# Two gate units moved from the filler of the mixer stage to the half-size products, rotation products and their loads moved within a head

## The chip, the cores and the metric

The kernel runs on one core of one Trainium2 chip. The time is the device time of one execution in microseconds (us); the value quoted is the median of three runs. A profiled execution gives a trace, whose span runs from the first to the last instruction; that execution has its own time, a little longer than its span.

## The reference, cut to what matters

Two sequences (256 and 512 tokens, together T = 768) pass through two layers of the same shape. Each layer projects the normalised tokens with one wide matrix, mixes them with a gated linear scan (HGRN2) and with differential attention, gates and adds the two branches, and goes through a convolutional feed-forward part and a gated embedding part. All is f32.

```
h = rms_norm(x, norm_mix_pre[l])
z = h @ w_in[l]                       # 1024 -> 6144 columns
q_h, f_fw, f_bw, i_h, g_h, q_d, k_d, v_d, gate_a, gate_b = split(z)
a = hgrn2_mixer(q_h, f_fw, f_bw, i_h, g_h, ...)     # 4 heads of 128, forwards and backwards
b = diff_attention(q_d, k_d, v_d, ..., cos, sin)    # 4 heads of 2 x 64
m = sigmoid(gate_a) * (a @ w_branch_a[l]) + sigmoid(gate_b) * (b @ w_branch_b[l])
x = x + rms_norm(m @ w_out[l], ...)                 # then conv_ffn and the gated embedding
```

The rotation (rope) inside the attention is `x * cos + concat(-x2, x1) * sin` on queries and keys.

## The kernel before, in words

Every f32 product is made of three passes over a high and a low part of each operand (`PASSES`), so each weight tile is loaded to `raw`, its high part is copied by ScalarE (`high`, line 2278, tile `whi`) and its low part is made by VectorE (`low`, line 1480, tile `wlo`).

The input projection `w_in` is cut into 24 units of 256 output columns (`IN_UNITS`): four "token" units (one for each head, its two value inputs, tokens in rows), twelve head units (three for each head) and eight gate units (written `(None, u)`). They are worked on in this order, and in three manners:

- units 0 and 1 (tokens of heads 0 and 1): whole, while the norm is still being made;
- units `I0` = 2 to `I1` - 1 = 13 (all twelve head units): by **half-size products**. The 1024 x 256 weight and the 1024 x 768 activations are each cut in 2 x 2 quarters, and seven products of quarter operands with sums of quarters take the place of eight (Strassen's scheme in Winograd's form). `in_quarters` issues 7 x 4 x 3 = 84 matmuls of 384 columns for each unit (line 1115), with ScalarE and VectorE forming the sums and copying the results;
- unit 14 (token unit of head 2) whole, and units `DENSE` = 15 to 23 whole too, but as **filler**: `project` cuts a unit in eight parts of 12 matmuls of 384 columns (line 1051; token units have parts of 24 or 12 matmuls of 256 columns, line 1034), and `mixers` puts the parts between the steps of the mixing of the four heads.

The mixing of a head runs in one order written out by hand for each engine. It has seven levels of the scan (`LEVELS`, k = 0 to 6) with one block of queries of the attention in each of the first six. On TensorE a level is: scores of block k + 1 (line 1004), the level's own products (line 946), the turned weights of block k (line 1014), the filler of the slot, the values of block k (line 1023). On VectorE: keys of the level, maximum of block k + 1 (line 1684), queries of the level (line 1641), `copy_level`, the weights of the block, then the low part of a filler's weight if the slot has a split. On ScalarE: copying out a finished half unit, the output of block k - 1 (line 2543), merged keys (line 2352), exponentials (line 2368), the copy of turned weights (line 2554), the high part of a weight if the slot has a split, and in the slots written there the loads for the next head (`load_qf`, `load_qk`) and its `silu`. After level 6 comes a tail: near products, slot T0, far products (line 970), turning of the attention's output (line 990), slot T1, the scan's output (lines 981 and 983), slot T2, the next head's diagonal and first scores (lines 917 and 1004), slot T3, turning of the scan's output, slot T4.

`SLOTS` says for each head how many filler parts go to each place: first `PRE`, then levels 0 to 6, then T0 to T4. Parts are numbered through all heads. The part with number 3 modulo 8 is where the next unit is split in high and low (`side_splits`); each part with number 3 modulo 4 ends a half unit, which ScalarE copies out of PSUM one slot later (`side_halves`, `side_out`); the next part waits for that copy, since both halves use banks 6 and 7.

The rotation of the next head's queries and keys (`att_rope`, three VectorE instructions over 1536 elements: `cqk`, `sqk`, `radd`) stands in the tail between `gla_keys` and `gla_output`. Its operands are loaded by `load_qk`, five DMAs issued by ScalarE after level 5.

## Time and profile before

| what | value |
|---|---|
| median of three runs | 2536.53 us (2536.14 to 2541.53) |
| profiled execution | 2538.45 us, its span 2536.5 us |
| TensorE busy | 2470.2 us, 97% of the span |
| VectorE busy | 1863.6 us, 73% |
| ScalarE busy | 1265.8 us, 50% |
| mean granted TensorE clock | 0.991 of full |

The busy time of TensorE is summed over overlapping, modelled ends, so 97% does not mean that it works at its peak. A granted clock of 1.00 is 2.4 GHz, one of 0.50 is 1.2 GHz. The two layers run the same program one after the other; in layer 0 the half-size products run from 59 to 235 us and the mixer stage from 247 to 544 us, in layer 1 the same stages from 1318 to 1493 us and from 1506 to 1804 us.

### The profile page before, as it was taken

The numbers are of one execution on the slowest core, as the hardware profiler recorded it, in microseconds if no ns is written. First come the engines' busy times: TensorE is split into PE (matmuls) and PEld (weight loads), VectorE is DVE, ScalarE is ACT, GpSimd is POOL, SyncE is SP. The second block draws the span as 40 slices with busy tenths as digits, with TensorE's granted clock in tenths as the row PEclk, the third lists the DMA queues.
The fourth block names the chain that finished last, engine by engine and source line by source line (L and its number), as shares of the span: only waits on it lengthen the run. The fifth ranks groups of instructions, "written<-read, shape, count | busy, mean of one in ns | idle before, by whom it ended". The sixth has DMA issues, their size and how long they took to land.

```text
span 2536.5 us, 41347 instructions
## 1 busy us (share of the span) xinstructions
PE 2470.2 (97%) x16634; PEld 2281.4 (90%) x16634; DVE 1863.6 (73%) x2579; ACT 1265.8 (50%) x1914; POOL 174.9 (7%) x236
## 2 busy tenths in 40 slices
PE   9999999899999999999999998999999999999998
PEld 9999888798899999888899998888888999997886
DVE  6666777765689899978575567777547889998784
ACT  4445554543445555456444445554434565564563
POOL 0001000100200000003110011000002000000031
PEclk9999999999999999999999999999999999999999
DMA  5454343244313233833234643342443233337421
GB/s 170 130 175 150 114 128 125 93 157 169 113 53 102 74 92 113 301 112 122 85 124 126 179 133 121 122 134 84 167 166 100 69 86 88 101 126 272 150 93 58
DMA packets 290269, 321.67 MB, mean 127 GB/s; under 512 B 10144, under 2 KB 223904, under 8 KB 290080
## 3 DMA queue, kind: packets, MB, share of 16 engines
q1 hardware_dynamic: 212192, 161.95, 21.3%
q10 hardware_dynamic: 77888, 157.10, 17.8%
q8 instruction: 132, 2.16, 0.4%
q14 instruction: 57, 0.47, 0.1%
HBM read 253.73 MB, written 65.27 MB: 126 GB/s over the span
## 4 chain that ended last, share of the span: by engine, by line
PE 87%; DVE 6%; ACT 3%; issue 2%; ACTq 1%; POOL 0%; DMA 0%; SPq 0%; POOLq 0%; DVEq 0%
PE ps L828 21%; PE ps L1115 14%; PE ps L1296 12%; PE ps L1051 9%; PE ps L786 5%; PE ps L1034 5%; PE ps L1402 4%; PE ps L1236 3%; PE ps L800 3%; PE ps L1262 2%; PE ps L1004 2%; PE ps L1382 1%; PE ps L886 1%; PE ps L1023 1%; PE ps L946 1%
## 5 line engine op out<-in xcount | busy, mean ns | idle before, releaser
L828 PE MATMUL ps<-hT_hi,whi 128*128 128x384 f32 x608 | 204.2, 336 | 1.0 <-ACT U L2910 0.6
L828 PE MATMUL ps<-hT_hi,wlo 128*128 128x384 f32 x608 | 203.3, 334 | 0.0
L828 PE MATMUL ps<-hT_lo,whi 128*128 128x384 f32 x608 | 203.3, 334 | 0.0
L1980 DVE TENSOR_TENSOR wlo<-raw,whi 128x1024 fp32r<-128x1024 f32 (+1 forms) x154 | 165.3, 1073 | 41.9 <-ACT whi L2895 41.9
L2910 ACT ACTIVATE U<-ps 128x384 f32<-128x384 f32 x152 | 74.7, 492 | 218.3 <-PE ps L828 218.3
L1296 PE MATMUL ps<-whi,PH_hi 128*128 128x512 f32 x456 | 179.3, 393 | 3.5 <-DVE PH_lo L1870 2.2
L1296 PE MATMUL ps<-whi,PH_lo 128*128 128x512 f32 x456 | 177.8, 390 | 0.0
L1296 PE MATMUL ps<-wlo,PH_hi 128*128 128x512 f32 x456 | 177.6, 389 | 0.0
L1480 DVE TENSOR_TENSOR wlo<-raw,whi 128x2048 fp32r<-128x2048 f32 x53 | 121.5, 2293 | 69.9 <-ACT whi L2278 69.9
L1051 PE MATMUL ps<-hT_hi,whi 128*128 128x384 f32 x512 | 142.5, 360 | 27.6 <-ACT hn L2386 18.6
L1584 DVE TENSOR_TENSOR wlo<-raw,whi 128x1024 fp32r<-128x1024 f32 (+1 forms) x98 | 102.8, 1069 | 77.2 <-ACT whi L2433 77.1
L828 PE MATMUL ps<-S_hi,whi 128*128 128x384 f32 x456 | 152.6, 335 | 0.0
L828 PE MATMUL ps<-S_lo,whi 128*128 128x384 f32 x456 | 152.5, 334 | 0.0
L828 PE MATMUL ps<-S_hi,wlo 128*128 128x384 f32 x456 | 152.5, 334 | 0.0
L2895 ACT ACTIVATE whi<-raw 128x1024 fp32r<-128x1024 f32 (+1 forms) x154 | 143.8, 934 | 5.1 <-DVE raw L1970 3.4
L1051 PE MATMUL ps<-hT_hi,wlo 128*128 128x384 f32 x512 | 135.6, 347 | 0.0
L1051 PE MATMUL ps<-hT_lo,whi 128*128 128x384 f32 x512 | 134.7, 345 | 0.0
L2827 ACT ACTIVATE PH_hi<-prod 128x768 fp32r<-128x768 f32 (+1 forms) x82 | 65.2, 797 | 136.7 <-PE ps L1296 130.9
L1115 PE MATMUL ps<-IS_hi,whi 128*128 128x384 f32 x384 | 128.7, 335 | 0.0
L1115 PE MATMUL ps<-IS_lo,whi 128*128 128x384 f32 x384 | 128.4, 334 | 0.0
L1115 PE MATMUL ps<-IS_hi,wlo 128*128 128x384 f32 x384 | 128.4, 334 | 0.0
L2278 ACT ACTIVATE whi<-raw 128x2048 fp32r<-128x2048 f32 x53 | 101.4, 1914 | 52.4 <-PE ps L800 18.0
(317 smaller groups left out, 7082.1 us busy)
## 6 DMA issues: line engine op xcount, KB each, us to landing
raw<-w_up_dram SPq DMA_DIRECT2D x88, 512.0 KB
raw<-w_in_dram SPq DMA_DIRECT2D x64, 512.0 KB
raw<-w_down_dram SPq DMA_DIRECT2D x60, 512.0 KB, 4.6
raw<-w_in_dram SPq DMA_DIRECT2D x16, 1024.0 KB
zT<-gst ACTq DMA_DIRECT2D x40, 384.0 KB, 2.6
GT<-zT ACTq DMA_DIRECT2D x16, 768.0 KB, 5.6
pD<-CG ACTq DMA_DIRECT2D x26, 384.0 KB, 2.3
zT<-hn ACTq DMA_DIRECT2D x48, 192.0 KB, 2.0
```

The lines of the kernel that those rows point to most:

```text
L786: ins = mm(ps[:, bank, 0:tn], W[b][:, s, w0:w0 + P], rhs[a][:, k, t0:t0 + tn], start=(i == 0), stop=(i == n - 1))
L828: ins = mm(ps[:, 4 * (j % 2) + bank, 0:TH], quarter(L, W[y], j, (w,))[:, 0, k * P:(k + 1) * P], sum_operand(a, x, k), start=(opens and k = ...
L1034: ins = mm(o, hT[x][:, k, t * P:(t + 1) * P], view(W[y][:], w[3] * ISLOTS + k * P, [[1024, 2], [1, P]]), start=(k == 0 and i == 0), stop=( ...
L1051: ins = mm(ps[:, bank, c0:c0 + TH], W[y][:, w[3], w0:w0 + P], hT[x][:, k, th * TH:(th + 1) * TH], start=(k == 0 and i == 0), stop=(k == KD ...
L1115: ins = mm(ps[:, 4 * (e % 2) + bank, 0:TH], in_quarter(L, W[y], e, (w,))[:, 0, k * P:(k + 1) * P], in_operand(a, x, k), start=(opens and k ...
L1296: ins = mm(ps[:, FIRST_BANK[q] + t, :], ph_slot(a, n)[:, k, t * P:(t + 1) * P], view(W[b][:], ring_at(L, n) + k * 512, [[1, 512]]), start= ...
L1402: ins = mm(ps[:, t, :], gate_tokens(a, 4 * u + k, t), W[b][:, w[3], k * 512:(k + 1) * 512], start=(u == 0 and k == 0 and q == 0), stop=(u ...
L1480: v.tensor_tensor(wlo[:, g, :], raw[:, s, :], whi[:, g, :].bitcast(F32), ALU.subtract)\
L1584: v.tensor_tensor(in_quarter(L, wlo, e, names), in_raw(e, names), in_quarter(L, whi, e, names).bitcast(F32), ALU.subtract)\
L1980: v.tensor_tensor(quarter(L, wlo, j, names), raw_quarter(j, names), quarter(L, whi, j, names).bitcast(F32), ALU.subtract)\
L2278: a(whi[:, g, :], raw[:, s, :], ACT.Copy).then_inc(w_hi, 1)
L2895: a(quarter(L, whi, j, names), raw_quarter(j, names), ACT.Copy)\
```

## The change

1. Two gate units, `(None, 0)` and `(None, 4)`, are worked on right behind the twelve head units and in the same manner, so fourteen units go by half-size products; their weights are loaded in two DMAs of 128 columns each instead of one of 256.
2. The filler has seven units instead of nine: 56 parts instead of 72 in each layer. `SLOTS` gives 14 parts to each head instead of 18, differently spread.
3. The rotation's three instructions are taken apart: `cqk` stands in level 6 between the level's keys and its queries, `sqk` behind the reduction that follows level 6, `radd` stays where all three stood.
4. `load_qk` is issued in level 4, ahead of that slot's split, instead of in level 5.
5. A split that falls on level 5 is made in T0 on both engines; VectorE's low parts of T0 and T1 come behind `gla_output` and the next head's first maximum instead of ahead of them.
6. The gates' first two blocks are awaited by name (`head_unit(None, NH)`) instead of by position.

```diff
-IN_UNITS = [(0, TOKEN_U), (1, TOKEN_U)] + [(h, u) for h in range(NH) for u in range(3)] + [(2, TOKEN_U), (3, TOKEN_U)]\
-    + [(None, u) for u in range(2 * NH)]
+IN_UNITS = [(0, TOKEN_U), (1, TOKEN_U)] + [(h, u) for h in range(NH) for u in range(3)] + [(None, 0), (None, NH)]\
+    + [(2, TOKEN_U), (3, TOKEN_U)] + [(None, u) for u in range(2 * NH) if u % NH]
-I0, I1 = 2, 14
-DENSE = 15
+I0, I1 = 2, 16
+DENSE = 17
-SLOTS = ((0, 2, 2, 2, 2, 2, 1, 1, 1, 0, 2, 1, 2), (0, 2, 2, 2, 2, 2, 1, 1, 1, 0, 1, 2, 2)) * 2
+SLOTS = ((0, 2, 2, 1, 1, 2, 1, 1, 1, 0, 1, 1, 1), (0, 2, 2, 2, 1, 1, 2, 1, 1, 0, 1, 1, 0),
+         (0, 2, 2, 1, 1, 2, 1, 1, 1, 0, 1, 1, 1), (0, 2, 2, 2, 1, 1, 2, 1, 1, 0, 1, 0, 1))
...
-    return [j + 1 for j, p in side_parts(h, s) if p == 3]
+    own = [j + 1 for j, p in side_parts(h, s) if p == 3 and s != NL - 1]
+    return [j + 1 for j, p in side_parts(h, NL - 1) if p == 3] + own if s == TAIL else own
...
-                    if h is None:
+                    if h is None and I0 <= j < I1:
+                        load(unit(L, j), [rows(w_in, L, 0, KD, 8 * HW + u * 256 + b * P, P) for b in range(2)])
+                    elif h is None:
...
@@ vector engine, level k of a head
                     if k + 1 < NT:
                         att_max(it, k + 1)
+                    if following and k == NL - 1:
+                        att_rope(it + 1, L, "cqk")
                     level_up_queries(it, k)
@@ vector engine, tail of a head
                 v.tensor_reduce(st_t[:, 0, :], SQ2, AX_X, ALU.add).then_inc(*A_dve.step("ss"))
+                if following:
+                    att_rope(it + 1, L, "sqk")
                 far_up(it)
...
-                    att_rope(it + 1, L)
-                side(TAIL)
-                side(TAIL + 1)
+                    att_rope(it + 1, L, "radd")
                 gla_output(it)
                 if following:
                     att_max(it + 1, 0)
+                side(TAIL)
+                side(TAIL + 1)
                 side(TAIL + 2)
@@ scalar engine, level k of a head
+                    if following and k == 4:
+                        load_qk(L, h + 1)
                     side(1 + k)
                     if following and k == 2:
                         load_qf(L, h + 1)
-                    if following and k == 5:
-                        load_qk(L, h + 1)
...
-                    unit_stored(L, N_IN - NH)
+                    unit_stored(L, head_unit(None, NH))
```

## Rows read from the trace of the kernel before

**Rows 1.** The page: busy time of engines, and the shares of the last chain.

```profile
PE 2470.2 (97%) x16634; PEld 2281.4 (90%) x16634; DVE 1863.6 (73%) x2579; ACT 1265.8 (50%) x1914; POOL 174.9 (7%) x236
PE 87%; DVE 6%; ACT 3%; issue 2%; ACTq 1%; POOL 0%; DMA 0%; SPq 0%; POOLq 0%; DVEq 0%
```

**Rows 2.** Windows of layer 0: length, busy time of each engine, granted clock, DMA.

```profile
59.00:235.00 176.00, 176.00 (x1022) 175.94 (x1021) 104.80 (x157) 78.30 (x118) 0.00 (x0) 1.00 0.47 143
247.00:320.00 73.00, 66.33 (x830) 60.62 (x830) 53.96 (x75) 39.81 (x68) 6.54 (x6) 0.95 0.38 120
320.00:396.00 76.00, 69.85 (x748) 62.09 (x737) 58.11 (x91) 42.67 (x72) 10.79 (x18) 0.96 0.36 116
396.00:472.00 76.00, 70.19 (x752) 63.58 (x751) 54.40 (x82) 40.06 (x66) 7.38 (x11) 0.98 0.37 116
472.00:545.00 73.00, 70.30 (x708) 64.74 (x709) 49.41 (x77) 32.11 (x59) 5.21 (x4) 0.98 0.40 138
```

**Rows 3.** The last chain in order of time: start, length, what.

```profile
64.23 170.56 PE ps L1115 x984
439.18 2.11 PE ps L1051 x12
450.85 3.86 PE ps L1051 x12
```

**Rows 4.** Timeline of TensorE, layer 0: idle time before an instruction in brackets.

```profile
303.67 1.01 PE L1051 MATMUL ps<-hT_hi,whi 128*128 128x384 f32 x2 [5.85 <-ACT hn L2386]
378.58 1.63 PE L970 MATMUL ps<-QP,KS 128*128 128x256 f32 x4 [2.28 <-ACT AX L2571]
391.35 0.62 PE L917 MATMUL ps<-Qb,KM 128*32 128x32 f32 x48 [2.75 <-DVE AX L1669]
450.85 1.01 PE L1051 MATMUL ps<-hT_hi,whi 128*128 128x384 f32 x2 [4.21 <-ACT gst L2386]
473.27 0.61 PE L1051 MATMUL ps<-hT_hi,whi 128*128 128x384 f32 x2 [2.08 <-ACT hn L2386]
```

**Rows 5.** Timeline of head 1, level 3, all engines, to level 4's scores.

```profile
348.98 1.13 PE L1004 MATMUL ps<-QK 64*128 64x512 f32 x4
350.15 1.23 DVE L1684 TENSOR_REDUCE mx<-ps 128x2 f32<-128x1024 f32 x1 [2.06 <-PE ps L1004]
351.61 0.69 ACT L2368 ACTIVATE PR<-ps,nb 128x512 f32<-128x512 f32 x1 [1.43 <-DVE nb L1686]
352.95 0.60 ACT L2554 ACTIVATE At<-ps 128x512 f32<-128x512 f32 x1
355.25 1.05 PE L1023 MATMUL ps<-vD,At 128*128 128x128 f32 x8
356.24 1.13 PE L1004 MATMUL ps<-QK 64*128 64x512 f32 x4
```

**Rows 6.** Timeline of head 1, level 4: the split of a filler's weight.

```profile
360.69 1.92 ACT L2278 ACTIVATE whi<-raw 128x2048 fp32r<-128x2048 f32 x1
362.64 2.29 DVE L1480 TENSOR_TENSOR wlo<-raw,whi 128x2048 fp32r<-128x2048 f32 x1 [0.92 <-ACT whi L2278]
```

**Rows 7.** ScalarE's issue of the rotation's loads, and the DMA view's landing time.

```profile
366.80 2.56 ACTq L2490 DMA_DIRECT2D QKs<-zT  x4
QKs<-zT ACTq DMA_DIRECT2D x32, 192.0 KB, 6.5
```

**Rows 8.** Timeline of VectorE and ScalarE in head 1's tail.

```profile
388.57 1.76 DVE L1679 TENSOR_TENSOR QK<-QK,QKs 128x1536 f32<-128x1536 f32 x1
390.25 0.95 DVE L1669 COPY AX<-ps 128x768 f32<-128x768 f32 x1
378.15 0.38 ACT L2571 ACTIVATE AX<-ps 128x256 f32<-128x256 f32 x1
```

**Rows 9.** Timeline of VectorE, head 2 to head 3, a split in T3.

```profile
472.55 2.29 DVE L1480 TENSOR_TENSOR wlo<-raw,whi 128x2048 fp32r<-128x2048 f32 x1 [1.90 <-ACT whi L2278]
474.76 1.02 DVE L1754 TENSOR_TENSOR AX<-ps,gT 128x512 f32<-128x512 f32 x2
```

**Rows 10.** Window behind the wait of 2.08 us, columns as in rows 2.

```profile
476.00:478.00 2.00, 2.00 (x8) 2.00 (x7) 1.46 (x3) 0.48 (x1) 0.00 (x0) 0.50 0.87 257
```

More of the change, by code:

```diff
@@ L1670, in gla_output, with att_rope @@
                 v.tensor_reduce(st_g[:, 0, :], SQ1[:], AX_X, ALU.add).then_inc(*G_out.step("ss"))
-            def att_rope(it, L):
+            def att_rope(it, L, n):
                 A = A_rope
-                dve.wait_ge(s_qk, it * 80 + 80)
-                dve.wait_ge(s_wr, L * 80 + 16)
-                for src, tab, n in ((QK, 0, "cqk"), (QKs, T, "sqk")):
+                if n == "cqk":
+                    dve.wait_ge(s_qk, it * 80 + 80)
+                    dve.wait_ge(s_wr, L * 80 + 16)
+                if n == "radd":
+                    done(A, it, "sqk")
+                    v.tensor_tensor(QK[:], QK[:], QKs[:], ALU.add).then_inc(*A.step("radd"))
+                else:
+                    src, tab = (QK, 0) if n == "cqk" else (QKs, T)
                     v.tensor_tensor(src[:], src[:], view(rope[:], tab, [[0, 2], [1, T]]), ALU.mult).then_inc(*A.step(n))
-                done(A, it, "sqk")
-                v.tensor_tensor(QK[:], QK[:], QKs[:], ALU.add).then_inc(*A.step("radd"))
             def att_max(it, n):
@@ L1801, in _ @@
                         low(unit(L, I1))
-                        att_rope(L * NH, L)
+                        for n in ("cqk", "sqk", "radd"):
+                            att_rope(L * NH, L, n)
                     in_sum(L, e, "c22")
```

## The prediction

> **What bounds the kernel now.** I read the page first: TensorE is busy 97% of the span and holds 87% of the chain that ended last, VectorE 6%, ScalarE 3% [rows 1]. So a change is worth what it takes from TensorE's own work, unless it opens or closes waits. The windows by stage show where waits are: none in the half-size products (176.0 of 176.0 us busy, VectorE at 104.8), but in the mixer stage the four windows hold 66.33 + 69.85 + 70.19 + 70.30 = 276.7 us of work in 298 us [rows 2]. 21.3 us of each layer's mixer stage are idle, about one in fourteen. TensorE's timeline then says what ended the idle time: ScalarE's copy of a half unit (5.85, 4.21, 2.08 us), ScalarE's copy ahead of the second far product (2.28), VectorE's output copy behind the rotation (2.75) [rows 4]; the remaining 4.1 us are many short ones. And the waits cost more than their length. After 4.21 us of waiting, 12 filler matmuls take 3.86 us where they take 2.11 elsewhere [rows 3], and behind the wait of 2.08 us the granted clock is 0.50, 1.2 GHz [rows 10]. I count four such spells in the stage (behind 5.85, 2.75, 4.21 and 2.08 us), each some 1.8 us dearer than full speed, 7.2 us. What a layer's mixer stage now loses is thus 21.3 + 7.2 = 28.5 us.
>
> **The work moved.** 84 matmuls at 170.56 / 984 = 173.3 ns make a unit by half-size products 14.56 us [rows 3]; two more are 29.1 us. 16 filler parts at about 2.09 us (2.11 in the row with its change-over [rows 3], 12 x 173.3 ns = 2.08) leave: 33.3 us. Net -4.2 us a layer, -8.4 us in all. The added ScalarE and VectorE work of the two units (78.30 / 12 = 6.5 and 104.80 / 12 = 8.7 us each) lies beside 14.56 us of TensorE, as it does for the other twelve [rows 2]; two 128-column loads in place of one are what the twelve do already. I cost both at nothing. With that cover gone they would cost at most the same 6.5 or 8.7 us each, but nothing in that stage is near.
>
> **What the short levels cost.** Take a level of attention on the long sequence. From the start of its scores to the end of the copy of turned weights is 353.55 - 348.98 = 4.6 us, and the values after it take 356.24 - 355.25 = 1.0, so no level is shorter than 5.6 us, whatever filler is left [rows 5]. With two parts it is 356.24 - 348.98 = 7.26 us; with one it would be 5.2 by TensorE's work, so a level with one part waits 0.4 us. Head 0 is worse: its parts there are of the token unit's half tiles, 12 matmuls of 256 columns, which by columns are 2.08 x 2/3 = 1.4 us, so its levels 2 and 3 wait 1.0 us each. Heads 1 to 3 have two such levels each.
>
> **What splits cost.** The high part starts 4.5 us after a level's scores and takes 1.92, the low part another 2.29 [rows 6], so the next level's keys and maximum start near 8.7 to 9.6 us after the scores. Behind a level of 7.26 us that is covered if the next is also long; head 1's level 3 has one part and follows a split in level 2, and its values come at 13.1 instead of 11.5 us: 1.6 us of waiting. In head 2 the split falls in level 4, and there `load_qk` is now issued ahead of it: 0.38 us and 2.56 us of ScalarE's queue [rows 7]. Queued behind it are the high part, the copy of half unit 35, the merged keys and the turned weights of block 5; TensorE waits for the copy (1.5 us) and again for the last of them (1.8). In head 0 the same loads stand ahead of a copy that part 8 waits for: 0.5 us; in head 1 the `silu` before part 24's copy: 0.3.
>
> **The rotation.** `cqk` and `sqk` take about 1.75 us each (the two before the row of 388.57 are of its size [rows 8]), and leave the stretch in which TensorE waited 2.75 us [rows 4]: that wait goes. `cqk` now stands ahead of level 6's queries, and near products wait for these. Its data land 6.5 us after each issue [rows 7], the last some 8 us after the first; the load leaves ScalarE about 6 us before `cqk` is reached, or more. Head 0 pays about 1.2 us there, heads 1 and 2 nothing, since level 5 of head 1 is long and head 2's is late anyway. `sqk` delays the far products by its 1.7 us; so far they waited until 378.5 us for ScalarE's copy [rows 4, 8], so most lies under that; I take 0.9 (head 0), 0.2 and 1.5 (with what ScalarE adds in head 2). ScalarE is free earlier, since `load_qk` no longer precedes `silu`: the wait of 2.28 goes, and the copies behind level 6 that made 5.85 and 4.21 no longer fall there, since part 11 is now in T2 and part 39 too.
>
> **The tails with less filler.** Head 0 has a split in T2, and the low part (2.29) stands ahead of the scan's output scaling: the turning waits 2.0 us. Head 1 has it in T3, and no filler in T4. The kernel before has the same order behind head 2: low part 472.55 to 474.8, then the product with the gate until about 475.7 [rows 9], and level 0 of the next head waits for that product. The two parts of T4 covered it; now TensorE is done turning and scoring near 471.8 on that clock, and waits 3.9 us. Head 3 has nothing in T3: from the end of T2's part to the scaled output is 3.4 us. Other short ones (head 1: 0.8 and 0.4, head 2: 1.0) I add as they come.
>
> **The sum.** New idle time in a layer: head 0 1.0 + 1.0 + 0.5 + 1.2 + 0.9 + 2.0 + 0.5 of short ones = 7.1; head 1 1.6 + 0.4 + 0.3 + 0.2 + 0.8 + 3.9 = 7.2; head 2 0.4 + 0.4 + 3.3 + 1.5 + 1.0 = 6.6; head 3 0.4 + 0.4 + 3.4 = 4.2. Together 25.1 us. To it come spells at 1.2 GHz: behind the 3.9 and the 3.4 surely, 3.6 us; behind the 2.0 (head 0) and the 3.3 in two pieces (head 2) I count one of two, 1.8. New loss 30.5 us against 28.5: +2.0. With -4.2 of work that is -2.2 us a layer, -4.4 in both. The profiled execution, 2538.45 us at a span of 2536.5, would come to about 2534 at a span of 2532; the median of the runs stands at 2536.5, so 2532.1.
>
> The Trainium skill (TensorE: Matmul & The Clock Gate, HAM oscillation) says that a stream of matmuls broken by waits falls back to half rate and pays for it at each break, and so speaks against thinning the filler. By that rule alone all four new waits would be followed by such a spell, the forecast's 5.4 us becoming 7.2 in a layer and the time 2535.7; the trace agrees as far as 0.50 behind 2.08 us of waiting goes.
>
> **Rivals.** (1) *The waits close more than I think.* Before's 28.5 us vanish nearly wholly, and the new short levels and tails cost only 22 to 25 us with their slow spells, because engines out of step re-align. Then -4.2 - 5 = about -9 a layer at best; I put it at -12 in all, 2524. For it: five named waits make up 17.2 of 21.3 us, and all have their cause removed. Against: each of the new ones follows from an order that is fixed in the program. (2) *The head is bound by its chain.* The mechanism is ScalarE's queue in level 4: if the loads wait there, or each of the three following heads pays the 3.3 us I gave to head 2 alone, and each such stall is followed by 1.8 us at 1.2 GHz, a layer has 2 x (3.3 + 1.8) = 10 us more; with half of that hidden by the parts around it, it is +5 a layer, and the time 2542. It decides once the extra idle exceeds 2.2 us a layer. For it: landing 6.5 us after issue and `cqk` now waits with queries, `copy_level` and near products queued behind it. Against: in head 1 TensorE has two parts in level 5. (3) *The change moves nothing*: loss grows by just the 4.2 us of work that went, 2536.5.
>
> **How the numbers follow.** Forecast (own range 2528 to 2536, loss within 2 us a layer of mine) 0.45; rival 1 0.25; rival 2 0.17; rival 3 0.13. The measurement can tell about 0.2%, 5.1 us, from no change. The forecast at -4.4 lies on its edge: 0.2 of its 0.45 are beyond. Faster 0.2 + 0.25 = 0.45; slower 0.17 and a little of rival 3, 0.18; within 0.37. The range leaves out the far halves of rivals 1 and 2: 2523 to 2541.
>
> **What the profile of the changed kernel would show.** Half-size products for 204 to 206 us at clock 1.00, with 14.56 us a unit; mixer stage 267 instead of 298 us. Idle time ended by line 2386 gone behind level 6; TensorE waiting some 4 us for line 1754's product at the start of head 2, some 3 us ahead of the last turning; levels with one part 5.6 us long; ScalarE's high part of head 2 behind the loads. The forecast is wrong if VectorE waits for the rotation's data by more than 2 us, or if more than four slow spells a layer are seen, or fewer than two.

## The result, and the profile after

The changed kernel takes 2544.64 us (median of eight runs, 2539.67 to 2547.38), the kernel before on the same chip 2538.48 us (eight runs, 2536.14 to 2541.53). The ratio is 1.0023, with a 95% interval of 1.0012 to 1.0034: slower by 6.2 us, where 4.4 us less had been forecast. It lies above the range of 2523 to 2541. The profiled execution took 2543.24 us at a span of 2541.4, 4.9 us more than the span before.

The page, with the busy times and the shares of the last chain, answers to [rows 1]:

```profile
span 2541.4 us, 41383 instructions
PE 2467.2 (97%) x16586; PEld 2272.0 (89%) x16586; DVE 1891.6 (74%) x2619; ACT 1279.1 (50%) x1938; POOL 196.9 (8%) x236
PE 81%; DVE 9%; ACT 3%; issue 3%; DMA 2%; POOL 1%; ACTq 1%; SPq 0%; POOLq 0%; DVEq 0%
```

TensorE has lost 6 points of the chain, and VectorE, the DMAs and GpSimd have them. GpSimd's busy time rose from 174.9 to 196.9 us with the same 236 instructions, which nothing in the diff asks for. That is the first hint of what was overlooked.

The windows of layer 0 answer to [rows 2], columns as there:

```profile
63.00:264.00 201.00, 201.00 (x1165) 200.97 (x1164) 117.96 (x175) 87.48 (x130) 0.00 (x0) 1.00 0.47 144
276.00:345.00 69.00, 61.44 (x800) 53.96 (x800) 53.97 (x76) 41.97 (x70) 11.27 (x9) 0.97 0.36 106
345.00:411.00 66.00, 61.81 (x698) 54.44 (x697) 55.62 (x83) 36.20 (x64) 11.91 (x11) 0.97 0.40 129
411.00:477.00 66.00, 57.54 (x671) 49.48 (x671) 54.87 (x81) 38.31 (x66) 10.75 (x12) 0.97 0.40 123
477.00:547.00 70.00, 64.14 (x662) 57.92 (x663) 47.71 (x83) 32.02 (x60) 7.13 (x10) 0.95 0.37 127
```

(From left to right: the window, its length, busy time of TensorE's matmuls, its weight loads, VectorE, ScalarE and GpSimd, the granted clock, the DMA share and GB/s.) The half-size products are as forecast: no idle time, clock 1.00. Their row in the last chain against [rows 3] (start, length, what) is

```profile
63.86 199.68 PE ps L1119 x1152
```

199.68 / 1152 is again 173.3 ns, and 199.68 - 170.56 = 29.1 us are added. The other side of the sum failed. The four windows of the mixer stage are 271 us long together, where 267 had been forecast. Here a head runs from the scores of its level 0 to those of the next head's level 0, and head 3 to the first product behind it. The four heads took 75.46 + 74.46 + 75.93 + 65.19 = 291.0 us before and take 69.05 + 63.10 + 69.55 + 63.30 = 265.0 now. The stage gave back 26.0 us in layer 0, where the filler that left was 33.3, and head 3 ends at 547.12 instead of 544.41 us, 2.7 us later. In layer 1 the heads gave back more: 292.0 us before and 264.0 now, 28.0. Added up over both layers, with the pieces between the stages, this profile is 4.9 us longer; the 6.2 us between the medians are of other executions too, so no sum over one trace has to meet them.

TensorE's timeline of layer 0 has the waits that are left, idle time in brackets, against [rows 4]:

```profile
325.59 1.65 PE L961 MATMUL ps<-QP,KS 128*128 128x128 f32 x12 [2.21 <-DVE QP L1645]
342.09 0.87 PE L921 MATMUL ps<-Qb,KM 128*32 128x32 f32 x48 [2.82 <-DVE AX L1673]
376.97 1.16 PE L1027 MATMUL ps<-vD,At 128*128 128x128 f32 x8 [1.28 <-ACT At L2566]
408.59 0.62 PE L921 MATMUL ps<-Qb,KM 128*32 128x32 f32 x48 [2.65 <-DVE AX L1673]
418.01 0.72 PE L950 MATMUL ps<-QP,KM 128*32 128x32 f32 x48 [3.04 <-DVE AX L1765]
474.83 0.87 PE L921 MATMUL ps<-Qb,KM 128*32 128x32 f32 x48 [2.82 <-DVE AX L1673]
542.80 1.54 PE L994 MATMUL ps<-ident,AX 128*128 128x128 f32 x6 [5.23 <-DVE AX L1758]
```

These seven are 20.1 of 25.8 us of idle time in the four heads (before: 20.95). Two things are to be seen. ScalarE's copies of half units, which ended the long waits before, are gone; six of the seven are now ended by VectorE. And the wait at the diagonal of the next head, which the forecast struck out, stands in all three heads that have a next one. Before, only head 1 had it (2.75 us). Layer 1 repeats the list but for one line: its three waits at the diagonal are 2.81, 2.54 and 2.81 us, and the wait of 2.21 at the near products is not there.

Windows of 2 us behind three of them show TensorE's clock at 0.50, 1.2 GHz, as [rows 10] did:

```profile
344.00:346.00 2.00, 2.00 (x8) 1.96 (x7) 1.80 (x3) 1.99 (x4) 1.92 (x3) 0.50 0.00 0
476.00:478.00 2.00, 2.00 (x8) 1.35 (x7) 1.06 (x4) 1.97 (x3) 1.90 (x3) 0.50 0.01 4
544.00:546.00 2.00, 2.00 (x8) 2.00 (x7) 1.97 (x4) 0.85 (x1) 0.00 (x0) 0.50 0.79 258
```

Read microsecond by microsecond, the clock was low at work behind the waits of 2.82 (342 to 348 us), 2.65, 2.82 (475 to 481) and 5.23 us. Busy time times missing clock comes to 9.4 us in the heads of layer 0, and to 8.6 by the same reading before, where I had counted four spells of 1.8 = 7.2 us. There were five in each layer before: the one left out stands behind the wait of 2.28 us (380 to 382 us at 0.50), and the one behind 5.85 is longer than the others (301 to 307 at 0.50).

The loss of layer 0 in this stage, idle time and low clock together:

| us | idle | low clock | together | four heads |
|---|---|---|---|---|
| before, forecast's reading | 21.3 | 7.2 | 28.5 | |
| before, this reading | 20.95 | 8.6 | 29.5 | 291.0 |
| after, forecast | 25.1 | 5.4 | 30.5 | |
| after, measured | 25.8 | 9.4 | 35.2 | 265.0 |

In layer 1, read as the heads' length less TensorE's busy time, idle time went from 21.8 to 25.0 us, and the low clock from 9.1 to 9.3. There the changed kernel has five spells at the low clock, behind the waits of 2.81, 2.54, 3.05, 2.81 and 5.23 us.

**Where the diagonal's wait comes from.** VectorE and GpSimd in the tail of head 0, timeline (selected rows):

```profile
322.91 1.76 DVE L1686 TENSOR_TENSOR QK<-QK,rope 128x1536 f32<-128x1536 f32 x1 [3.47 <-DMA QKs<-zT]
324.58 0.95 DVE L1645 TENSOR_TENSOR QP<-QP,TOT 128x768 f32<-128x768 f32 x1
327.21 1.75 DVE L1686 TENSOR_TENSOR QKs<-QKs,rope 128x1536 f32<-128x1536 f32 x1
327.50 1.54 POOL L2205 TENSOR_SCALAR st_t<-st_t 128x6 f32<-128x6 f32 x1 [49.24 <-DVE st_t L1737]
329.12 1.38 POOL L2207 TENSOR_TENSOR st_t<-st_t,half_neg 128x6 f32<-128x6 f32 x1
330.53 1.66 DVE L1743 SCALAR_TENSOR_TENSOR O<-O,st_t,sl_row 128x128 f32<-128x128 f32 x6 [0.89 <-POOL st_t L2207]
333.46 2.83 POOL L2235 TENSOR_TENSOR TOT<-F 128x768 f32<-128x768 f32 x1 [2.96 <-DVE F L1611]
333.82 1.15 DVE L1621 TENSOR_SCALAR KS<-FZ,lbtab 128x768 f32<-128x768 f32 x2
335.00 2.10 DVE L1623 TENSOR_TENSOR KM<-KS 128x768 f32<-128x768 f32 x1
336.37 1.42 POOL L2235 TENSOR_TENSOR TOT<-TOT 128x384 f32<-128x384 f32 x1
337.03 2.38 DVE L1625 TENSOR_TENSOR QP<-Qb,F 128x1536 f32<-128x1536 f32 x1
339.33 1.75 DVE L1683 TENSOR_TENSOR QK<-QK,QKs 128x1536 f32<-128x1536 f32 x1
341.00 0.94 DVE L1673 COPY AX<-ps 128x768 f32<-128x768 f32 x1
```

First `cqk` waits 3.47 us for the last of the loads; behind it stand level 6's queries and with them the near products. Then the tail. A tiny GpSimd step on 128 x 6 elements takes 1.54 us beside `sqk`. `KM` and `QP`, beside GpSimd's first two totals, take 2.10 and 2.38 us. In the kernel before (the rows are of head 1's tail) the step took 0.20, `KM` 0.96 and `QP` 1.75:

```profile
374.64 0.20 POOL L2193 TENSOR_SCALAR st_t<-st_t 128x6 f32<-128x6 f32 x1 [50.61 <-DVE st_t L1728]
380.32 2.22 DVE L1617 TENSOR_SCALAR KS<-FZ,lbtab 128x768 f32<-128x768 f32 x2 [0.62 <-PE ps L970]
382.57 0.96 DVE L1619 TENSOR_TENSOR KM<-KS 128x768 f32<-128x768 f32 x1
383.45 1.75 DVE L1621 TENSOR_TENSOR QP<-Qb,F 128x1536 f32<-128x1536 f32 x1
```

From the start of the head's reduction `ss` to the end of the diagonal's copy, VectorE took 391.20 - 373.49 = 17.7 us in head 1 before and takes 15.6 there now, as in head 0 (341.94 - 326.36). Only `cqk` has left that stretch; `sqk` moved within it. TensorE's own way through the tail became shorter as well: by the wait of 2.28 in head 1, by one part of filler (2.1 us) and the wait of 5.85 in head 0, where there had been no such wait at the diagonal. Both arrive earlier, and the wait stays in head 1 and is new in heads 0 and 2.

### The profile page after: what moved, and what is told of

Read it like the earlier page. It is cut to its first block, busy times and chain, and to the rows that moved or that the text cites. A ratio compares the mean times of both kernels' runs of the same rounds, so it can differ in the third digit from the quotient of the medians.

```text
span 2541.4 us, 41383 instructions
## 1 busy us (share of the span) xinstructions
PE 2467.2 (97%) x16586; PEld 2272.0 (89%) x16586; DVE 1891.6 (74%) x2619; ACT 1279.1 (50%) x1938; POOL 196.9 (8%) x236
## 4 chain that ended last, share of the span: by engine, by line
PE 81%; DVE 9%; ACT 3%; issue 3%; DMA 2%; POOL 1%; ACTq 1%; SPq 0%; POOLq 0%; DVEq 0%
PE ps L832 21%; PE ps L1119 16%; PE ps L1300 10%; PE ps L790 5%; PE ps L1406 4%; PE ps L1055 4%; PE ps L1038 4%; PE ps L1240 3%; PE ps L804 3%; PE ps L1266 2%; PE ps L1008 1%; PE ps L1386 1%; PE ps L890 1%; PE ps L1027 1%; DVE mx L1691 1%
## 5 line engine op out<-in xcount | busy, mean ns | idle before, releaser
L832 PE MATMUL ps<-hT_hi,whi 128*128 128x384 f32 x608 | 204.1, 336 | 0.9 <-ACT U L2922 0.5
L832 PE MATMUL ps<-hT_lo,whi 128*128 128x384 f32 x608 | 203.2, 334 | 0.0
L832 PE MATMUL ps<-hT_hi,wlo 128*128 128x384 f32 x608 | 203.1, 334 | 0.0
L1992 DVE TENSOR_TENSOR wlo<-raw,whi 128x1024 fp32r<-128x1024 f32 (+1 forms) x154 | 165.3, 1074 | 41.9 <-ACT whi L2907 41.9
L1588 DVE TENSOR_TENSOR wlo<-raw,whi 128x1024 fp32r<-128x1024 f32 (+1 forms) x114 | 119.8, 1072 | 91.0 <-ACT whi L2445 90.9
L1119 PE MATMUL ps<-IS_hi,whi 128*128 128x384 f32 x448 | 150.0, 335 | 0.0
L1119 PE MATMUL ps<-IS_lo,whi 128*128 128x384 f32 x448 | 149.6, 334 | 0.0
L1119 PE MATMUL ps<-IS_hi,wlo 128*128 128x384 f32 x448 | 149.6, 334 | 0.0
L2907 ACT ACTIVATE whi<-raw 128x1024 fp32r<-128x1024 f32 (+1 forms) x154 | 143.7, 933 | 5.0 <-DVE raw L1982 3.3
L2445 ACT ACTIVATE whi<-raw 128x1024 fp32r<-128x1024 f32 (+1 forms) x114 | 106.6, 937 | 54.3 <-ACT hn L2467 18.9
L832 PEld LDWEIGHTS ps<-hT_hi,whi 128*128 128x128 f32 x608 | 114.1, 188 | 2.7 <-ACT U L2922 1.2
L832 PEld LDWEIGHTS ps<-hT_hi,wlo 128*128 128x128 f32 x608 | 114.1, 188 | 0.0
```

Of the source, the lines that this page charges most:

```text
L832: ins = mm(ps[:, 4 * (j % 2) + bank, 0:TH], quarter(L, W[y], j, (w,))[:, 0, k * P:(k + 1) * P], sum_operand(a, x, k), start=(opens and k = ...
L1119: ins = mm(ps[:, 4 * (e % 2) + bank, 0:TH], in_quarter(L, W[y], e, (w,))[:, 0, k * P:(k + 1) * P], in_operand(a, x, k), start=(opens and k ...
L1588: v.tensor_tensor(in_quarter(L, wlo, e, names), in_raw(e, names), in_quarter(L, whi, e, names).bitcast(F32), ALU.subtract)\
L1992: v.tensor_tensor(quarter(L, wlo, j, names), raw_quarter(j, names), quarter(L, whi, j, names).bitcast(F32), ALU.subtract)\
L2445: a(in_quarter(L, whi, e, names), in_raw(e, names), ACT.Copy).then_inc(*((w_hi, 1) if part == "T3N4" else in_hi.step(f"{part}{e}")))
L2907: a(quarter(L, whi, j, names), raw_quarter(j, names), ACT.Copy)\
```

## The experiments

Fifteen kernels were run, each with runs of the kernel before on the same chip, and each ratio is to those. The theories that an expectation weighs are named in it; a letter holds for its own group of runs.

### One half of the change at a time

`units_alone` has fourteen units and the new `SLOTS`, with rotation, loads and low parts as before. `rotation_alone` is the reverse:

```diff
-IN_UNITS = ... + [(None, 0), (None, NH)] + [(2, TOKEN_U), (3, TOKEN_U)] + [(None, u) for u in range(2 * NH) if u % NH]
-I0, I1 = 2, 16
-DENSE = 17
+IN_UNITS = ... + [(2, TOKEN_U), (3, TOKEN_U)] + [(None, u) for u in range(2 * NH)]
+I0, I1 = 2, 14
+DENSE = 15
```

and the old `SLOTS`; items 3 to 5 of the change stay.

> The fourteen units and the new SLOTS alone; rotation, its loads and the low parts stand where they stood before the change. Theory V (the changed kernel loses on VectorE's chain from level 6 to the next head's diagonal, where the rotation work only changed its place, 19 us long with or without it): about 2 to 6 us faster than the changed kernel, 2538 to 2542. Theory S (the thinner filler loses, and the moved rotation wins back what it was meant to, some 3.3 us for each of six heads): about 20 us slower than the changed kernel, 2565.

> The kernel before with only the rotation, its loads and the low parts moved. Theory V: within 4 us of the kernel before, since the same VectorE instructions lie between level 6 and the diagonal; the wait for the loads and the slower neighbours on GpSimd take back what is won. Theory S: up to 3.3 us faster for each of six heads, so as much as 15 to 20 us.

`units_alone`: 2549.19 us, ratio 1.0037 (1.0024 to 1.0050). `rotation_alone`: 2526.41 us, 0.9951 (0.9939 to 0.9964). The two halves have opposite signs. The moves (items 3 to 5 together; no run has the rotation's place alone) give 12.1 us, less than the 15 to 20 of theory S and three times what theory V allowed. `units_alone` lies between its two ranges too, 4.5 us behind the changed kernel where S had said 20. The units cost 10.7 us on the old order (2549.19 - 2538.48) and 18.2 on the new one (2544.64 - 2526.41), so the two do not add up: with fourteen units the moves are worth 4.5 us (2549.19 - 2544.64) instead of 12.1.

The diagonal's wait shows what either half does to it, first in `rotation_alone` (head 1, the only one of layer 0 with such a wait), then in `units_alone` (heads 0, 1 and 2):

```profile
387.21 0.87 PE L920 MATMUL ps<-Qb,KM 128*32 128x32 f32 x48 [2.81 <-DVE AX L1672]
342.11 0.87 PE L920 MATMUL ps<-Qb,KM 128*32 128x32 f32 x48 [4.06 <-DVE AX L1672]
410.57 0.87 PE L920 MATMUL ps<-Qb,KM 128*32 128x32 f32 x48 [4.24 <-DVE AX L1672]
479.00 0.62 PE L920 MATMUL ps<-Qb,KM 128*32 128x32 f32 x48 [2.74 <-DVE AX L1672]
```

So the moves leave head 1's wait as long as it was (2.75 before), even with all the filler in place. The thinner filler opens the same wait in the other two heads. With both halves it is 2.82, 2.65 and 2.82 us: the moves take 1.2 and 1.6 us off the first two and nothing off the third.

`rotation_alone` loses 16.2 us idle and 8.3 by low clock in its four heads, 24.5, which is 5.0 less than before; its heads sum to 286.3 us, 4.7 less. From there to the changed kernel the loss grows by 35.2 - 24.5 = 10.7 us and 33.3 us of filler leave: 22.6 us shorter by that account, 21.3 (286.3 - 265.0) by the heads. In layer 1 the loss grows by the same 10.7 us. That is the quantity the forecast missed: thinning the filler opens 10.7 us of loss a layer, while the changed order had shortened the old waits by itself, with the filler still there (in layer 0 the wait of 5.85 us became 3.94, and in place of the one of 4.21 stands one of 2.13).

### The two suspected orders in the tail

`cqk_behind_copy` lets level 6's queries and the level's copy go ahead of `cqk`:

```diff
-                    if following and k == NL - 1:
-                        att_rope(it + 1, L, "cqk")
                     level_up_queries(it, k)
                     copy_level(it, k)
+                    if following and k == NL - 1:
+                        att_rope(it + 1, L, "cqk")
```

> The changed kernel with the first rotation product behind level 6's queries and copy instead of ahead of the queries. If its wait for the loads holds up the near products (2.21 us in head 0), that wait goes and the chain behind it is 1.9 us shorter in head 0 only: 3 to 4 us faster in all, 2541. Rival: the wait just shifts to the diagonal, no change.

2546.40 us, 1.0028 (1.0017 to 1.0039). That is the rival's outcome, and not the 2541 expected. The wait of 2.21 at the near products is gone, and waits of 1.13, 1.14 and 1.12 us appear at the far products of three heads; the diagonal's wait is 2.83. The wait for the loads was real in layer 0 of the changed kernel's profile (layer 1 has none), and taking it away is worth nothing by itself: VectorE's stretch from `ss` to the diagonal's copy is 15.6 us in head 0 here too.

`low_ahead` puts VectorE's low parts of T0 and T1 back ahead of `gla_output`:

```diff
                     att_rope(it + 1, L, "radd")
+                side(TAIL)
+                side(TAIL + 1)
                 gla_output(it)
                 if following:
                     att_max(it + 1, 0)
-                side(TAIL)
-                side(TAIL + 1)
```

> The changed kernel with VectorE's low parts of T0 and T1 ahead of the output copy again. Only head 3 has one there. If it is what slows GpSimd's instruction from 0.2 to 2.06 us ahead of the last turning, the wait of 5.23 us becomes 3.4 and both layers together win 3.7 us, 2541. Rival: no change, since the same low part then delays the output copy.

2538.75 us, 1.0002 (0.9993 to 1.0011): 5.9 us of the change's loss come back, 3.7 had been expected. The wait of 5.23 in head 3 became 3.37, as expected, in both layers, and GpSimd's step there takes 0.20 us again. The heads sum to 260.6 us in layer 0, 261.8 in layer 1, 6.6 us less than in the changed kernel; in that one profiled execution (2543.18 us, the slowest of eleven) the part between the two mixer stages took 5.9 us more. Of the 6.6 us 4.8 are in the two heads 3. Head 0 of layer 0 is 2.3 us shorter because the wait of 2.21 us at the near products did not come in this profile, and that is not the edit's. What stood there in the changed kernel:

```profile
538.09 2.28 DVE L1484 TENSOR_TENSOR wlo<-raw,whi 128x2048 fp32r<-128x2048 f32 x1
538.37 2.06 POOL L2205 TENSOR_SCALAR st_g<-st_g 128x6 f32<-128x6 f32 x1 [10.99 <-DVE st_g L1674]
540.52 1.32 POOL L2207 TENSOR_TENSOR st_g<-st_g,half_neg 128x6 f32<-128x6 f32 x1
541.87 1.27 DVE L1758 TENSOR_SCALAR AX<-AX,st_g 128x128 f32<-128x128 f32 x6 [1.50 <-POOL st_g L2207]
```

The last line stands in the changed kernel ahead of the wait of 5.23 us. The low part starts 0.28 us ahead of GpSimd's tiny step and runs beside it, and the step takes 2.06 us instead of 0.2. So the forecast's 3.4 us became 5.23: the low part delays VectorE's scaling through GpSimd's result, which that scaling still waits for (1.50 us) when the low part is done.

### What filler is worth, and what GpSimd's totals cost

`third_filler` is the changed kernel with 36 of the 96 matmuls of each gate unit of the filler (the products are incomplete): 60 x 173.3 ns x 6 units x 2 layers = 125 us less work of TensorE. `rotation_third_filler` does the same to `rotation_alone`, with 8 units, 166 us less:

```diff
-                    for i, (x, y) in enumerate(PASSES):
+                    for i, (x, y) in ((0, PASSES[0]),) if k + 1 < KD else ((0, PASSES[0]), (2, PASSES[0])):
```

> The changed kernel with 36 instead of 96 matmuls in each gate unit of the filler (their products are left incomplete): 6 x 60 x 173.3 ns = 62.4 us less TensorE work in a layer, 125 in both. Theory C (a head has a chain through ScalarE and VectorE that is hardly shorter than it is now, so filler that goes only uncovers it): the four heads lose less than 25 us of the 62 in a layer, 2495 or more in all, and TensorE's idle time grows by the rest. Theory P (TensorE's work sets the head's length): 2420 to 2440.

> The same cut in the kernel with twelve units by half-size products, eighteen filler parts a head and the rotation moved: 8 x 60 x 173.3 ns = 83.2 us less in a layer. Theory C: its heads come out about as long as those of the changed kernel with the same cut (the chain is the same), so some 25 + 21 us shorter in a layer than with all the filler. Theory P: 2360.

`third_filler`: 2517.10 us, 0.9913 (0.9895 to 0.9931), 27.5 us for 125 of work. `rotation_third_filler`: 2477.31 us, 0.9756 (0.9738 to 0.9774), 49.1 us for 166. The heads still take 249.9 and 258.9 us in layer 0, with 59 and 54 us idle. Of the 62.4 us taken from a layer of the changed kernel, 15.1 came back; idle time (length less busy time, 26.1 in the changed kernel) took 33.0, and the low clock, now in ten spells, another 13.2 (22.6 us instead of 9.4). So theory C's bounds hold for `third_filler`, but not the whole of the rest is other engines' chain. For `rotation_third_filler` it had set heads as long as those of `third_filler`, 46 us shorter; they are 9.0 us longer than these and 27.4 us shorter than with all the filler. So in the thin version a microsecond taken from the filler of gate units gives back 0.22 on the average, and in the full one 0.30; between the two kernels (33.3 taken, 21.3 given back) it was 0.64. The first two are averages over ever emptier heads, but they say where the changed kernel stands: with 265.0 us, 15 above a length that it keeps even with most of its filler gone, part of it by the low clock.

`totals_late` takes GpSimd's first two totals for the next head away from VectorE's `KM` and `QP` and makes them behind the second `rstd` with the others; `rotation_totals_late` does it in `rotation_alone`:

```diff
                     rstd(A_pool, it, st_t[:, 2, :], st_t[:, 1, :], st_t[:, 0, :], P, "ms", "rs", NT)
-                    if h + 1 < NH:
-                        gla_totals(it + 1, range(2))
                     done(G_out, it, "ss")
...
                     if h + 1 < NH:
-                        gla_totals(it + 1, range(2, NL))
+                        gla_totals(it + 1)
```

> The changed kernel with GpSimd's first two level totals behind its second rstd, so that they no longer run beside VectorE's key sum and query product (2.10 and 2.38 us there, 0.96 and 1.75 when alone). Theory V (VectorE's chain ends the wait of 2.8 us at the diagonal): each of three heads is 1.8 us shorter, with a shorter slow spell behind it, 10 to 14 us in all, 2532. Rival: the totals then slow what stands behind the diagonal, and nothing is won.

> The same move in the kernel with the rotation alone. There only one of three heads waits at the diagonal (2.81 us), so 2 to 5 us in all, 2522 to 2524; if GpSimd's later work falls beside VectorE's scaling of the output, no change.

`totals_late`: 2541.47 us, 1.0012 (1.0003 to 1.0021). `rotation_totals_late`: 2516.97 us, 0.9913 (0.9900 to 0.9927), 9.4 us less than `rotation_alone`. The same edit is worth 3.2 us in thin heads, where 10 to 14 had been expected, and 9.4 in full ones, where 2 to 5 had been. In the full kernel the low clock gave more of it than idle time did: in layer 0 the low clock costs 3.2 us instead of 8.3, and idle time is 15.5 instead of 16.8 (length less busy time). The trace of `totals_late`, tail of head 0:

```profile
333.62 0.96 DVE L1623 TENSOR_TENSOR KM<-KS 128x768 f32<-128x768 f32 x1
334.50 1.75 DVE L1625 TENSOR_TENSOR QP<-Qb,F 128x1536 f32<-128x1536 f32 x1
338.93 0.62 PE L921 MATMUL ps<-Qb,KM 128*32 128x32 f32 x48 [1.03 <-DVE AX L1673]
341.43 3.22 POOL L2235 TENSOR_TENSOR TOT<-F 128x768 f32<-128x768 f32 x1
343.24 3.29 DVE L1758 TENSOR_SCALAR AX<-AX,st_g 128x128 f32<-128x128 f32 x6
345.94 1.08 PE L994 MATMUL ps<-ident,AX 128*128 128x128 f32 x6 [3.47 <-DVE AX L1758]
```

`KM` is back at 0.96 us and `QP` at 1.75, and the diagonal's wait falls from 2.82 to 1.03: the cause of that part of it is shown. But the totals now run beside the scaling of the scan's output, which takes 3.29 us (1.36 there in the changed kernel), and with one part of filler in T2 nothing covers that: 3.47 us of waiting at the turning. In the full kernel two parts do, and the wait there is 0.40.

### How good each version can be made

`fourteen_mended` is the changed kernel with `low_ahead` and `totals_late` together. `fourteen_respread` is that with two parts of filler moved from level 6 to the tails of heads 1 and 3. `rotation_spread` is `rotation_totals_late` with one part moved from level 6 to level 5 in heads 0 and 2, and `rotation_split_first` is `rotation_totals_late` with the rotation's loads issued behind the split of level 4. `fourteen_best` has that last edit on top of `fourteen_respread`.

```diff
-         ..., (0, 2, 2, 2, 1, 1, 2, 1, 1, 0, 1, 1, 0), ..., (0, 2, 2, 2, 1, 1, 2, 1, 1, 0, 1, 0, 1))
+         ..., (0, 2, 2, 2, 1, 1, 2, 0, 1, 0, 1, 1, 1), ..., (0, 2, 2, 2, 1, 1, 2, 0, 1, 0, 2, 0, 1))
```

```diff
+                    side(1 + k)
                     if following and k == 4:
                         load_qk(L, h + 1)
-                    side(1 + k)
```

> The changed kernel with both mends: VectorE's low parts ahead of the output copy, GpSimd's totals behind its second rstd. If they are independent: 6 and 3 us off 2544.6, so 2535 to 2537, just ahead of the kernel before and about 20 us behind the twelve-unit kernel with the same rotation and totals (2517). If fourteen units can be had for their 8.4 us of less work once the chain is mended, it would be 2509.

> The same with filler shifted to where TensorE waits: head 1's part of level 6 to T4 (its wait of 2.5 to 3.0 us, and the split that falls there then stands behind the product with the gate), head 3's part of level 6 to T2 (its wait of 3.4 us). Theory C gives 2 to 5 us a layer, 4 to 10 in all, 2527 to 2533; it stays behind 2517. Rival: the near products then wait as much longer, no change.

> The kernel with twelve units, rotation moved and totals late, with the filler part of level 6 in heads 0 and 2 moved to level 5, so that the copy of part 11 no longer stands behind ScalarE's sigmoids. The wait of 3.94 us in head 0 and the slow spell behind it go, as ought 1 to 2 us of the near products' wait in head 2: 4 to 6 us a layer, 2505 to 2509. Rival: GpSimd and VectorE's chain ends later anyway and the wait moves to the diagonal, 2514 or more.

> The same twelve-unit kernel (2517) with the rotation's loads issued behind the split of level 4 instead of ahead of it. In head 1, the only head with a split there, TensorE's waits of 1.60 and 0.79 us go, and the loads come 2 us later. 0 to 2 us faster a layer, 2513 to 2517. If instead the data come too late for the first rotation product, the near products wait and it is as much slower.

> fourteen_respread (2528.4 us) with the loads behind the split of level 4, the edit that gave 1 us in the twelve-unit kernel. Theory A: the fourteen-unit kernel stays some 10 us behind the twelve-unit one (2515.9), since its heads are as long as their chains: 2526 to 2529. Theory B (the order, not the chain, costs it): the step is worth 5 us or more here, since level 4's waits follow each other in three heads: 2520 to 2523.

| kernel | us | ratio (95%) | four heads, layer 0 |
|---|---|---|---|
| fourteen_mended | 2536.61 | 0.9993 (0.9984 to 1.0002) | 260.2 |
| fourteen_respread | 2528.35 | 0.9964 (0.9952 to 0.9977) | 254.2 |
| fourteen_best | 2530.35 | 0.9974 (0.9964 to 0.9983) | 257.9 |
| rotation_spread | 2517.60 | 0.9922 (0.9909 to 0.9934) | 283.2 |
| rotation_split_first | 2515.89 | 0.9912 (0.9899 to 0.9926) | 279.2 |

`fourteen_mended` and `fourteen_respread` are where they had been expected. Neither edit behind `rotation_totals_late` moves the time by more than the intervals (the spread had been expected to give 8 us or more): the wait of 3.94 us that the spread closed in head 0 came back there as 1.06 at the near products and 2.80 at the turning, and the split ahead of the loads shortened head 1 from 70.03 to 67.67 us but the whole by only 1.1. Moving two parts of filler to the tails of the fourteen-unit kernel gave 8.3 us, the largest of its mends. Its profile shows that less from idle time (23.1 to 21.8 us in layer 0, 23.1 to 22.0 in layer 1) than from the low clock, which cost 6.8 us in either layer before the move and 0.0 and 4.5 after it. The last edit gave nothing (2530.35 against 2528.35; the intervals overlap), and is 1.4 us above theory A's range, far from theory B's. Head 2's wait of 0.77 us behind the loads did become 0.36; its 257.9 us in the table against 254.2 are layer 0 with 6.3 us of low clock against none, and in layer 1 the two kernels take 257.2 and 257.8. The best version found is the twelve-unit kernel with the new rotation, late totals and the split first, 0.9% faster than the kernel before; the best with fourteen units is 12 us behind it.

### VectorE's work alone

`tiny_rotation` is the changed kernel with the rotation's three instructions cut to 16 of 768 columns in heads 1 to 3 (the rotated queries and keys are not computed); `twelve_tiny_rotation` does the same to `rotation_alone`.

```diff
+                w = 16 if it % NH else T
...
-                    v.tensor_tensor(QK[:], QK[:], QKs[:], ALU.add).then_inc(*A.step("radd"))
+                    v.tensor_tensor(QK[:, :, 0:w], QK[:, :, 0:w], QKs[:, :, 0:w], ALU.add).then_inc(*A.step("radd"))
```

> The changed kernel, with the three rotation instructions of heads 1 to 3 (both layers) cut from 768 to 16 of their columns per half, so that their results are not the rotated queries and keys; TensorE's work, ScalarE's, the loads and every wait stay. About 3 x 1.6 = 4.8 us of VectorE's work leave each of six heads, 29 us in all, and none of TensorE's. Theory A (the heads with less filler are paced by VectorE's chain): half of it or more comes back in the time, 14 to 25 us, 2520 to 2531. Theory B (TensorE's own work still sets the pace, and VectorE is in the way at single places only): the slow diagonal waits close, 2 to 3 us a head at most in three heads a layer, and less where the loads are what is waited for: 3 to 8 us, 2537 to 2542.

> The same cut of the rotation's products, in the kernel with twelve units by half-size products and full filler (rotation_alone, 2526.4 us). Theory A: filler covers VectorE here, so the cut gives much less than in the fourteen-unit kernel, under 10 us: 2517 to 2525. Theory B: it gives the same as there.

`tiny_rotation`: 2522.57 us, 0.9946 (0.9929 to 0.9962), 22.1 us less than the changed kernel. `twelve_tiny_rotation`: 2512.89 us, 0.9902 (0.9888 to 0.9917), 13.5 us less than `rotation_alone`. Not one matmul was taken away, and three quarters of the 29 us of VectorE's work came back in thin heads, nearly half in full ones. That is theory A's range in the first kernel (14 to 25), and more than its "under 10" in the second: VectorE's chain is what the thin heads wait for in the main, and it counts in the full ones too. In head 0 of layer 0 the timeline shows it: the rotation's instructions at 0.2 us, `KM` and `QP` still slowed by GpSimd, and no wait at the diagonal.

```profile
321.02 0.19 DVE L1687 TENSOR_TENSOR QK<-QK,rope 128x32 f32<-128x32 f32 x1 [1.38 <-DMA QKs<-zT]
330.65 2.10 DVE L1623 TENSOR_TENSOR KM<-KS 128x768 f32<-128x768 f32 x1
332.68 2.38 DVE L1625 TENSOR_TENSOR QP<-Qb,F 128x1536 f32<-128x1536 f32 x1
336.25 0.63 PE L921 MATMUL ps<-Qb,KM 128*32 128x32 f32 x48
```

In heads 0 to 2 the stretch from `ss` to the diagonal's copy is 12.9, 12.9 and 13.6 us, and none of them waits at the diagonal. The idle time of layer 0's heads falls from 25.8 to 18.4 us and the loss by low clock from 9.4 to 4.4: 12.4 us together, and the heads shorten by 265.0 - 252.4 = 12.6.

## Why the prediction was wrong

**What held.** The units: 173.3 ns a matmul, 29.1 us a layer, no idle time in their stage. The levels with one part: 5.7 us (forecast 5.6), with waits of 0.92 and 0.93 us in head 0 (1.0 each) and 0.24 to 0.27 in the later heads (0.4 each). Head 1's wait behind a split was 1.28 (1.6). ScalarE's copies no longer end the long waits, as forecast. The added work of ScalarE and VectorE beside the two units cost nothing, as set. Total idle time was 25.8 against 25.1, but that agreement is luck, a sum of misses of both signs.

**The step that failed** is the sentence on the rotation: "`cqk` and `sqk` ... leave the stretch in which TensorE waited 2.75 us: that wait goes." It stayed, at 2.82, 2.65 and 2.82 us. `rotation_alone` has it in head 1 at 2.81 us, so the moves do not close it even where all the filler stands. Three things were wrong in the sentence. `sqk` did not leave the stretch but moved within it. TensorE comes to the diagonal sooner as well, by the filler and by the wait that were taken from it. And GpSimd, nowhere in the sum, came to stand beside VectorE: `totals_late` puts 1.6 to 1.8 us of each of these waits down to its totals. These three waits are 8.3 us that the sum had at nothing.

**Waits priced too low or too high.** The near products of head 0 waited 2.21 us in layer 0 instead of 1.2, since `cqk` stood 3.47 us for the loads, which left ScalarE only at 313 us; that was also the sign the forecast had named for itself (more than 2 us). Layer 1 has no such wait. The end of head 3 cost 5.23 instead of 3.4, by the low part beside GpSimd's step. In return, head 0's wait of 2.0 at the turning did not come, since the diagonal's wait ahead of it gave VectorE the time; head 2 waited 0.70 and 0.77 where 3.3 had been set; head 1's end was 3.04 instead of 3.9.

**The low clock.** Three spells of 1.8 us had been set. Four came in layer 0, and two of them lasted 6 us and more: 9.4 us in place of 5.4. Layer 1 had five, 9.3 us, which is the forecast's other sign of being wrong (more than four), though the kernel before had five as well. The Trainium skill (TensorE: Matmul & The Clock Gate, HAM oscillation) was named for "all four new waits", 7.2 us; what that section describes is a loop that waits long for a DMA in every turn, so "all four" went further than it does. The trace has a spell behind the 5.23 and behind each diagonal's wait. Behind head 1's 3.04 there is none in layer 0 (418 to 420 us at 1.00), and one in layer 1 behind 3.05 (1679 to 1682 at 0.54). So counting waits gives neither the number nor the size.

**The sum.** Forecast per layer: -4.2 of work, +2.0 of loss, of which idle time is +3.8 (25.1 - 21.3) and the low clock -1.8 (5.4 - 7.2). Measured in layer 0: +5.7 of loss (35.2 - 29.5), idle time +4.9 and the low clock +0.8; in layer 1 +3.4, of which the low clock is +0.2. So the term that the forecast had as a gain, fewer spells at the low clock, was no gain in either layer. In layer 0 that is 2.6 us of the miss, and idle time, where the misses of both signs nearly cancel, is 1.1. Nor do the readings add up: 33.3 us of filler less 5.7 of loss would shorten the heads by 27.6 us, and they shortened by 26.0 (in layer 1 by 28.0, where 29.9 were due). No run shows where these 1.6 and 1.9 us went. Of the loss in layer 0, 5.0 us less come from the moves and 10.7 more from thinning the filler. The forecast had both mixed in one list of waits, and so did not see that the first part alone was worth nearly three times its whole gain (12.1 us against 4.4).

**The rivals.** Rival 2 had the right direction and, by luck, a size near it (2542 against 2544.6); that the heads are bound by a chain is what the experiments show. Its mechanism was wrong: it blamed ScalarE's queue in level 4, where head 2 waited 0.70 and 0.77 us instead of 3.3, and `fourteen_best`, which takes the loads from in front of the split, gains nothing. In heads 0 to 2 the chain is VectorE's through the tail, with GpSimd's steps beside it.

## What to carry to other kernels

In this kernel filler could be taken from a stage only down to the length of the other engines' chain through it. Work out that length for each head before pricing the filler at its own duration: cutting VectorE's work alone (22 us back for 29) or most of the filler (27.5 us back for 125) shows on which side one is. Read the granted clock of both cuts too: in layer 0 of the changed kernel the waits of 2.65 to 2.82 us cost another 1.7 to 3.2 us each by the low clock, and the one of 3.04 nothing. When an edit has two halves, time each alone; here one gave 12 us and the other cost 18. And when a wait's cause is moved, ask what else arrives earlier by the same edit, TensorE included.

## What the runs showed of the hardware

Where an instruction of VectorE and one of GpSimd overlap, one of the two is held up, by about the time that they overlap. In the changed kernel the first total ran from 333.46 to 336.29 us and `KM` started at 335.00 and took 2.10 us instead of 0.96: 1.14 more, at an overlap of 1.29. `QP` started at 337.03, the second total ended at 337.79, and `QP` took 2.38 instead of 1.75. The first total itself took 2.83 us where it took 1.77 before; the product `KS` that ran beside it kept its 1.15. The step on 128 x 6 elements, 0.20 us alone, ended at 329.04 beside a product of VectorE that ended at 328.96, and at 540.43 beside a low part that ended at 540.37, so a tiny operation can cost as much as what it meets. The kernel before has it too: `KS`, twice 0.6 us alone (1.15 in the changed kernel, x2), took 2.22 beside the total from 379.25 to 381.02. The Trainium skill (SBUF — State Buffer, SBUF: two separate sides) says that the two engines share a pair of ports, and that with such operands one instruction holds it alone to its end; the trace agrees, in these ends. An edit that shifts either engine by a microsecond is therefore to be looked at from both sides.
